# The mixer of a DeltaNet and Conformer block in another order: GLU projections first, q and k left un-normalised, decay products in column tiles, x turned un-normalised, projections one step at a time between the levels

**Profile.** One profiled execution on the slowest core, in us unless ns is written; L12 is line 12 of the kernel. 1 busy time (PEld: TensorE's weight loads), 2 busy tenths in 40 slices (PEclk: granted clock), 3 DMA queues, 4 the chain that ended last, 5 costly groups with the idle time before them and its releaser, 6 DMA issues.

```text
span 1240.6 us, 14139 instructions
## 1 busy us (share of the span) xinstructions
PE 1208.3 (97%) x5876; PEld 571.2 (46%) x5876; DVE 394.6 (32%) x925; ACT 161.0 (13%) x301; POOL 7.6 (1%) x27
## 2 busy tenths in 40 slices
PE   8999999999999999999999999999999999999997
PEld 6787888875533333333333333333333333333332
DVE  3485788242523121112221112312111122221112
ACT  2232100310111100010101001110000101001002
POOL 2000000000000000000000000000000000000000
PEclk9999988999999999999999999999999999999999
DMA  6322121189899999999999999999999999999996
GB/s 190 136 103 102 69 69 68 69 317 422 324 409 426 429 428 426 427 428 427 427 429 425 427 430 427 427 427 428 428 425 429 426 428 428 426 427 429 426 427 252
DMA packets 45777, 436.39 MB, mean 352 GB/s; under 512 B 6137, under 2 KB 6490, under 8 KB 20842
## 3 DMA queue, kind: packets, MB, share of 16 engines
q1 hardware_dynamic: 45570, 435.31, 84.2%
q10 hardware_dynamic: 136, 0.10, 0.1%
HBM read 434.35 MB, written 1.05 MB: 351 GB/s over the span
## 4 chain that ended last, share of the span: by engine, by line
PE 82%; DMA 12%; DVE 3%; ACT 1%; SPq 1%; issue 0%; DVEq 0%; ACTq 0%
PE psum L786 77%; DMA ring<-in_w_gate_up 12%; PE psum L1146 2%; PE psum L1115 1%; SPq L408 1%; PE psum L1121 1%; DVE ring L1542 1%; DMA acc<-in_x 0%; PE psum L807 0%; DVE ring L1403 0%; ACT ring L556 0%; DVE acc L1741 0%; DVE ring L1399 0%; PE psum L1053 0%; PE psum L843 0%
## 5 line engine op out<-in xcount | busy, mean ns | idle before, releaser
L786 PE MATMUL psum<-ring 128*64 128x512 f32 (+8 forms) x4872 | 1042.2, 524 | 20.4 <-DMA ring<-in_w_gate_up 9.6
L786 PEld LDWEIGHTS psum<-ring 128*64 128x64 f32 (+5 forms) x4872 | 469.6, 155 | 544.5 <-issue 483.7
L1678 DVE COPY ring<-psum 128x512 f32<-128x512 f32 x33 | 22.8, 691 | 508.4 <-PE psum L786 508.4
L705 ACT ACTIVATE ring<-psum 128x512 f32<-128x512 f32 x33 | 19.7, 598 | 384.5 <-PE psum L786 384.5
L1673 DVE TENSOR_TENSOR ring<-psum,gain 128x512 f32<-128x512 f32 x32 | 22.1, 692 | 144.3 <-PE psum L1115 144.3
L786 PE MATMUL psum<-acc,early 128*64 128x512 f32 x256 | 62.0, 605 | 0.0
L728 ACT ACTIVATE ring<-psum 128x512 f32<-128x512 f32 x33 | 19.7, 597 | 242.9 <-PE psum L786 242.9
L1471 DVE SCALAR_TENSOR_TENSOR ring<-ring,early 128x256 f32<-128x256 f32 x120 | 50.1, 478 | 0.8
L1686 DVE TENSOR_TENSOR ring<-psum,tabE 128x512 f32<-128x512 f32 x60 | 38.6, 686 | 28.4 <-PE psum L1146 28.4
L1146 PEld LDWEIGHTS psum<-ident,ring 128*128 128x128 f32 x264 | 28.3, 141 | 24.5 <-issue 24.5
L724 ACT ACTIVATE ring<-ring 128x512 f32<-128x512 f32 x32 | 20.2, 632 | 141.4 <-DVE ring L1689 141.4
(11 more groups left out here) (229 smaller groups left out, 404.1 us busy)
## 6 DMA issues: line engine op xcount, KB each, us to landing
ring<-in_w_gate_up SPq DMA_DIRECT2D x127, 2048.0 KB, 31.6
ring<-in_w_down SPq DMA_DIRECT2D x63, 2048.0 KB, 31.1
ring<-in_w_in SPq DMA_DIRECT2D x6, 2048.0 KB, 8.2
ring<-in_w_merge SPq DMA_DIRECT2D x4, 2048.0 KB, 8.1
ring<-in_w_out SPq DMA_DIRECT2D x2, 2048.0 KB, 13.9
ring<-in_w_conv_out SPq DMA_DIRECT2D x1, 2048.0 KB, 7.8
ring<-in_w_dn_out SPq DMA_DIRECT2D x1, 2048.0 KB, 8.2
ring<-in_w_gate_up SPq DMA_DIRECT2D x2, 1024.0 KB, 44.0
```

What stands on the lines that cost most here:

```text
L705: nc.scalar.activation(gu_s[:, 0:512].rearrange("p (four c) -> p four c", c=P), pb[0].rearrange("p (c four) -> p four c", c=P), ACT.Copy). ...
L786: return nc.tensor.matmul(o, l, r, start=a, stop=z, **kw)
L1678: V.tensor_copy(gu_s[:, 512:1024].rearrange("p (four c) -> p four c", c=P), pb[1].rearrange("p (c four) -> p four c", c=P)).then_inc(S["ev ...
```

**Starting point.**

- time, median of 3 runs: 1245.01 us (1244.95 to 1245.95)
- the profiled execution's own time: 1242.32 us
- its span: 1240.6 us
- TensorE busy: 1208.3 us, 97%
- VectorE busy: 394.6 us, 32%
- ScalarE busy: 161.0 us, 13%
- bytes moved by DMA: 436.39 MB, mean 352 GB/s
- mean granted TensorE clock: 0.992

**Reference program.**

```python
hn = rms_norm(h, norm_mix_g)
q_p, k_p, v_p, a_p, b_p, go_p, glu_p = split(hn @ w_in)   # 512, 512, 512, 4, 4, 512, 1024 columns
q, k, v = split(silu(causal_depthwise_conv(concat(q_p, k_p, v_p), conv_qkv_w)))   # 4 taps
q = l2_norm(q) * 128 ** -0.5        # per head of 128 channels
k = l2_norm(k)
beta = sigmoid(b_p)
g = -exp(a_log) * softplus(a_p + dt_bias)
o = chunked_gated_delta_rule(q, k, v, g, beta)   # a triangular solve per chunk, state over the chunks
o = rms_norm(o, dn_norm_g) * silu(go_p)
y_a = o @ w_dn_out
u = (glu_p + b_glu)[..., :512] * sigmoid((glu_p + b_glu)[..., 512:])
u = causal_depthwise_conv(u, conv_dw_w) + conv_dw_b     # 31 taps
y_b = silu(layer_norm(u)) @ w_conv_out + b_conv_out
gates = sigmoid(hn @ w_merge + b_merge)                 # 2048 columns
x = x + (gates[..., :1024] * y_a + gates[..., 1024:] * y_b) @ w_out
out = rms_norm(x + moe(rms_norm(x)))                    # 32 experts, top 4
```

**Patch.** The GLU blocks are projected first, then k, q, v, the output gate and the merge gates. x is transposed as it is, half by half, while its squares are summed; the reciprocal roots are spread over the partitions by products of ones with a diagonal, and VectorE applies them with the gain when it copies the turned x. q and k are not normalised: k's reciprocal sum of squares is folded into beta and with it into the decay matrix and the decayed k, the square root of it plus epsilon scales v, and for q a term of its squares stands in for epsilon in the norm of the output, where q's scale cancels. The decay and beta columns come from eight products in four column tiles of 32, summed by a second small product. Between the small products of the levels one step (one of the eight products) of a projection is placed at a time, and VectorE serves the short convolutions of v and single taps between them. The layer norm of the wide convolution and the head norms stand ahead of the last projections. The norm-gain transpose, kD and kB copies, weight-load halves and semaphores around this are changed with it and cut here.

```diff
...
-GB0, GA0, GO0, MG0 = 12, 16, 20, 24
+GB0, GA0, KP0, QP0, VP0, GO0, MG0 = 0, 4, 8, 12, 16, 20, 24
+ROW_OF = {KP0: K0, QP0: Q0, VP0: V0}
...
-                c0 = [0, HW_, 2 * HW_, 3 * HW_ + 2 * H + HW_ + 512, 3 * HW_ + 2 * H + HW_, 3 * HW_ + 2 * H][g]
+                c0 = [3 * HW_ + 2 * H + HW_ + 512, 3 * HW_ + 2 * H + HW_, HW_, 0, 2 * HW_, 3 * HW_ + 2 * H][g]
...
-            keep_warm(9, 2 * P, 7)
-            pe.wait_ge(s_const, 4)
-            pe.wait_ge(s_rows, 16 * 10)
-            nc.tensor.transpose(pb[0][:, 0:N_COLS], rowsA[0:N_COLS, :], ident[0:N_COLS, 0:N_COLS]).then_inc(s_ptr, 1)
-            nc.tensor.transpose(pb[1][:, 0:WIDE * CT], rowsB[0:WIDE * CT, :], ident[0:WIDE * CT, 0:WIDE * CT]).then_inc(s_ptr, 1)
-            keep_warm(7, 2 * P, 7)
-            pe.wait_ge(s_cols, 2)
-            for k in range(KT):
-                if k == 0:
-                    pe.wait_ge(s_xn, 3)
-                for n, c0 in UNITS:
-                    src = xmn[0:META, k * P:(k + 1) * P] if n == META else xn[:, (c0 - META) // P, k * P:(k + 1) * P]
-                    last = nc.tensor.transpose(pb[k][:, c0:c0 + n], src, ident[0:n, 0:n])
-                last.then_inc(s_ht, 1)
-            pe.wait_ge(s_ha, KT // 2)
-            pe.wait_ge(s_hv, KT // 2)
+            keep_warm(5, 2 * P, 6)
+            pe.wait_ge(s_const, 6)
+            pe.wait_ge(s_nm, 16)
+            nc.tensor.transpose(pb[7][:, 480:480 + KT], rowsN[0:KT, :], ident[0:KT, 0:KT]).then_inc(s_ptr, 1)
+            pe.wait_ge(s_meta, 16)
+            turn_x(META, 0, xm[0:META, :], True)
+            pe.wait_ge(s_x, 16)
+            turn_x(P, META, acc[:, 0, :], False)
+            mm(pb[7][:, 288:416], ones, ones)
+            pe.wait_ge(s_x1, 16)
+            turn_x(P, META + P, acc[:, 1, :], False).then_inc(s_ht, 1)
+            for _ in range(6):
+                mm(pb[7][:, 288:416], ones, ones)
+            pe.wait_ge(s_ss, 5)
+            mm(pb[0][:, SEQ:SEQ + META], ones[0:META, :], dg[0:META, 0:META])
+            mm(pb[0][:, SEQ + META:SEQ + META + P], ones, dg[:, META:META + P]).then_inc(s_ht, 1)
+            mm(pb[1][:, SEQ:SEQ + P], ones, dg[:, META + P:SEQ]).then_inc(s_ht, 1)
...
-            def project(i, between=lambda k: None):
-                if i >= PROJ_BANKS:
-                    freed(i - PROJ_BANKS)
-                g = i // 4
-                wait_mixw(pe, g)
-                _, w = mix_group(g)
+            nxt, step_k = [0], [0]
+            def fill_one(until=N_PROJ):
+                i, k = nxt[0], step_k[0]
+                if i >= until:
...
+                if i == 0:
+                    pe.wait_ge(s_hv, k + 1)
+                    if k == KT // 2:
+                        wait_mixw(pe, 0)
+                _, w = mix_group(i // 4)
                 c0 = META if i >= GO0 else 0
-                for k in range(KT):
-                    last = mm(pb[i % PROJ_BANKS][:, 0:SEQ - c0], w[:, k, (i % 4) * P:(i % 4 + 1) * P], hnT[:, k, c0:SEQ],
-                              k == 0, k == KT - 1)
-                    between(k)
-                last.then_inc(s_proj, 1)
...
-            def l2_sum(i):
-                if i >= 4:
-                    pe.wait_ge(s_l2r, i - 3)
-                mm(pb[3 + i % 4][:, 0:SEQ], ones[:, :], tmpB[:, i % H, :]).then_inc(s_l2, 1)
...
+                last = mm(pb[i % PROJ_BANKS][:, 0:SEQ - c0], w[:, k, (i % 4) * P:(i % 4 + 1) * P], hnT[:, k, c0:SEQ], k == 0, k == KT - 1)
+                if k == KT - 1:
+                    last.then_inc(s_proj, 1)
+                    nxt[0] += 1
+                step_k[0] = (k + 1) % KT
+            def project_up_to(i):
+                for _ in range(KT * (i - nxt[0]) - step_k[0]):
+                    fill_one()
...
-            def decay_sum(u):
-                n, c0 = UNITS[u]
-                def part(k):
-                    last = mm(pb[7][0:n, 2 * H * u:2 * H * (u + 1)], hnT[:, k, c0:c0 + n], wab[:, k, :], k == 0, k == KT - 1)
-                    if k == KT - 1:
-                        last.then_inc(s_abm, 1)
...
+            for k in range(KT):
+                j = k % 4
+                last = mm(pb[6][32 * j:32 * (j + 1), 0:SEQ], wab[:, k, :], hnT[:, k, :], k < 4, k >= 4)
+            last.then_inc(s_abm, 1)
+            project_up_to(GA0 + 3)
+            pe.wait_ge(s_pd, 1)
+            pe.wait_ge(s_cols, 4)
             for u, (n, c0) in enumerate(UNITS):
-                pe.wait_ge(s_gbc, u + 1)
-                for h in range(H):
-                    last = mm(heads(3 + u, n)[:, h, :], gbc[0:n, u, h, :], tri[0:n, 0:n])
-                last.then_inc(s_gr, 1)
+                last = mm(pb[6][0:n, SEQ + 2 * H * u:SEQ + 2 * H * (u + 1)], part_sums[:, c0:c0 + n], pick)
...
-                pe.wait_ge(s_bbc, u + 1)
-                for h in range(H):
-                    last = mm(beta_rows(u)[:, h, :], bbc[0:n, u, h, :], ident[0:n, 0:n])
-                last.then_inc(s_brow, 1)
...
             for l in range(N_LVL):
-                pe.wait_ge(s_lyv, solved)
                 for u in lvl_units[l]:
                     n, _ = UNITS[u]
+                    pe.wait_ge(s_lyv, solved_at[u])
                     for h in range(H):
-                        last = mm(small_at(u, "x")[:, h, 0:n // 2], aT[0:n, u, h, 0:n], half(inv[0:n, u, h, 0:n], l, 0))
+                        last = mm(small_at(u, "x")[:, h, :], aT[0:n, u, h, 0:n], half(inv[0:n, u, h, 0:n], l, 0))
+                        if h == 1 and u > 0:
+                            fill_one()
                     last.then_inc(s_lx, 1)
-                fill(1)
+                    fill_one()
                 for u in lvl_units[l]:
                     n, _ = UNITS[u]
                     nx += 1
                     pe.wait_ge(s_lxv, nx)
                     if l > 0 and 4 << l <= n:
                         for h in range(H):
-                            mm(small_at(u, "y")[:, h, 0:n // 2], invT[0:n, u, h, 0:n], half(xlv[0:n, u, h, 0:n], l, 0))
+                            mm(small_at(u, "y")[:, h, :], invT[0:n, u, h, 0:n], half(xlv[0:n, u, h, 0:n], l, 0))
+                            if h == 3 or h == 1 and u > 0:
+                                fill_one()
                     for h in range(H):
-                        last = mm(small_at(u, "yt")[:, h, 0:n // 2], xlv[0:n, u, h, 0:n], half(invT[0:n, u, h, 0:n], l, 1))
+                        last = mm(small_at(u, "yt")[:, h, :], xlv[0:n, u, h, 0:n], half(invT[0:n, u, h, 0:n], l, 1))
+                        if h == 1 and u > 0:
+                            fill_one()
                     last.then_inc(s_ly, 1)
-                solved += len(lvl_units[l])
-                if l % 2 == 0:
-                    fill(1)
-            fill(N_PROJ)
+                    fill_one()
+                    solved += 1
+                    solved_at[u] = solved
+                if l == 1:
+                    queries()
+                if l == 3:
+                    turn_values(0)
+                    turn_values(1)
+                if l == 4:
+                    turn_values(2)
+            project_up_to(MG0 + 3)
             pe.wait_ge(s_lyv, solved)
+            pe.wait_ge(s_kta, 12)
+            pe.wait_ge(s_kbd, 24)
...
-            fill(1, N_PROJ)
+            project_up_to(MG0 + 4)
...
-            pe.wait_ge(s_uc, CT)
-            for c in range(CT):
-                last = mm(pb[5][:, 0:TOK], ones[:, :], ucT[:, c, :], c == 0, c == CT - 1)
-            last.then_inc(s_lm, 1)
-            fill(1, N_PROJ)
+            project_up_to(MG0 + 5)
...
+            project_up_to(MG0 + 6)
+            output(1)
+            for h in range(H):
+                last = mm(heads(4)[:, h, :], kD[:, 1, h, :], vn[:, h, :])
+            last.then_inc(s_su, 1)
+            project_up_to(MG0 + 7)
+            pe.wait_ge(s_sv, H)
+            new_values(2)
+            head_squares(1)
+            project_up_to(MG0 + 8)
+            output(2)
+            project_up_to(MG0 + 9)
+            head_squares(2)
+            project_up_to(MG0 + 10)
+            pe.wait_ge(s_uc, CT)
+            for c in range(CT):
+                last = mm(pb[7][:, 0:TOK], ones[:, :], ucT[:, c, :], c == 0, c == CT - 1)
+            last.then_inc(s_lm, 1)
+            project_up_to(MG0 + 11)
             pe.wait_ge(s_lsq, 1)
             for c in range(CT):
                 last = mm(pb[6][:, 0:TOK], ones[:, :], scr3[:, c, :], c == 0, c == CT - 1)
             last.then_inc(s_lv, 1)
-            fill(1, N_PROJ)
-            output(1)
-            for h in range(H):
-                last = mm(heads(4)[:, h, :], kD[:, 1, h, :], vn[:, h, :])
-            last.then_inc(s_su, 1)
-            fill(1, N_PROJ)
-            pe.wait_ge(s_sv, H)
-            new_values(2)
-            head_squares(1)
-            fill(1, N_PROJ)
-            output(2)
+            project_up_to(N_PROJ)
...
+            v.wait_ge(s_x1, 16)
```

(184 more changed lines are left out.)

488 lines of the change are left out of this document (211 added, 277 removed).

**Effect.** New time over old: 0.9748, so faster.

| | before | after |
|---|---|---|
| time, median of 3 runs | 1245.01 us | 1213.91 us (1212.39 to 1215.56) |
| span of the profiled execution | 1240.6 us | 1212.2 us |
| TensorE busy | 1208.3 us, 97% | 1187.0 us, 98% |
| VectorE busy | 394.6 us, 32% | 371.7 us, 31% |
| mean granted TensorE clock | 0.992 | 0.998 |

The ratio of the times is 0.9748, 95% interval 0.9726 to 0.977: 31.1 us faster. The three executions of the kernel after lie between 1212.4 and 1215.6 us, so a difference of another kernel to it is uncertain by 1.5 us.

The account below looks back on a forecast made before the run. TensorE was taken to bound the mixer, and DMA the expert stage, kept at 913 us. Gains of 6 (start), 8 (removed work), 6 (levels) and 5 us (gaps) sum to 25 us: 1220 us, 8 times in 10 between 1210 and 1236 us.

Parts of the forecast that it names:

- A microsecond saved in the mixer arrives at the end: Mixer ahead of the DMA-bound expert stage: time taken off TensorE's path there should shorten the whole almost in full.
- Start: Before the first projection: projections would begin at 11 to 12 us instead of 17.50 us, 6 us won.
- Removed work: TensorE in the mixer: norm sums worth 3.7 us, turned beta rows 2, decay products 2 to 3; about 8 us won.
- The price of one product: TensorE products of 272 columns in the mixer: 32 instructions, taken as 16 products, take 14.90 us, 0.47 us each.
- Levels: From 121.7 to 222 us: single projection steps between small products win back half the low-clock and idle loss, 6 us.
- Gaps of the decay chain and the closing norms: TensorE idles 2.6 us and 2.7 us behind these two chains; running them under projections wins 5 us.
- The way to the other side: Levels wait for VectorE and TensorE's clock falls: 5 us a level, 35 us, 1255 us; slower by over 0.2%: 0.07.

**Why the prediction was right, and where a size was off.**

The forecast was 1220 us in a range of 1210 to 1236 us; 1213.91 us was measured. The main cause of the outcome is that the mixer's TensorE stream, which sets when the expert stage can begin, became 28.8 us shorter (327.2 to 298.4 us from the start to the first work behind the routing) while the expert stage kept its length (913.4 and 913.8 us). Two parts of it are the largest, and both were tested. One is the order of work in the seven levels that build the inverse: in the kernel before, with both engines' orders of the levels changed and nothing else, the levels took 90.3 us instead of 100.3 us, and the time fell from 1243.8 to 1232.3 us. The other is the products that TensorE no longer makes: with those of the norms and of beta put back, then those of the decay columns, the stretches that hold them grew by 6.6 us and, at the same clock, by 4.2 us.

- **A microsecond saved in the mixer arrives at the end.** Right. With the removed products put back unread the kernel took 1220.75 us, 6.8 us more than 1213.91 us, for products of 6.6 us.
- **Start, forecast 6 us.** Right: the projections begin 5.4 us earlier, at 12.06 us instead of 17.50 us. No run tests this part by itself, and it varies: in the kernel with the decay products put back the start came at 14.12 us, where the products ahead of it took twice as long up to 10.8 us.
- **Removed work, forecast 8 us.** Too small. The norm and beta products gave 6.6 us (forecast 5.7 us). The decay products gave 4.2 us (forecast 2 to 3 us): with them put back the stretch up to the turning of k took 63.2 instead of 60.7 us, although that kernel lost nothing there to the clock and the kernel after lost 1.7 us. The price of one product, 0.47 us, was right, but not the count beside it: the 14.90 us of the row are 64 instructions and 32 products, not 32 and 16.
- **Levels, forecast 6 us.** This is the term that was most mis-sized: "With single steps of projections between the small products I expect half of that back", that is half of some 12 us of low clock and idle time. Nearly all of it came back. In the kernel before with both orders changed as many TensorE instructions took 90.3 us instead of 100.3 us, at a granted clock of 1.00 instead of 0.91 and with 0.6 us of idle time instead of 2.9 us. In the kernel after the clock is 1.00 too, and the idle time 1.7 us. The step also named only half of the cause, TensorE's single steps. Alone in the kernel before they made it slower, 1255.7 us, because TensorE waited 9.7 us for masks behind 12 taps that VectorE still ran in one piece. VectorE's taps spread alone changed nothing (1242.9 us). Only both together gave the gain. That the range held does not show the step right: the kernel after had VectorE's order changed as well.
- **Gaps of the decay chain and the closing norms, forecast 5 us.** Right by the traces: TensorE's waits there were 1.6 + 1.0 us in the decay chain and 2.7 us at the closing norms, and are gone but for 0.7 us, so 4.6 us. No run tests this part.
- **What no term held.** The kernel after has a new fall of the clock at 30 us, with granted clocks of 0.78 and 0.80 over two stretches of 4 us. It gives 1.7 us back.
- **The way to the other side, waits and a low clock in every level, 35 us and 1255 us.** It did not happen in the kernel after. The danger is real but smaller. The single steps with VectorE's old order brought waits in six of seven levels and 13 us in the kernel before; that its time, 1255.7 us, is the figure forecast here is chance. The steps in one piece cost the kernel after 9.7 us (1223.6 us), about 5 us of it by waits and 5 us by one fall of the clock.

The parts, 5.4 + 6.6 + 4.2 + 10.0 + 4.6 - 1.7, make 29.1 us, beside the 28.4 us between the profiled spans and the 31.1 us between the medians. The kernel before varies by 5 us between executions (1240.5 to 1246.0 us, with mean clocks from 0.994 to 0.989), so the parts cannot be closed more tightly. The two profiles divide the 28.8 us in another way that agrees: TensorE's idle time ahead of the expert stage fell from 13.1 to 5.9 us (314.1 us of 327.2 us busy, then 292.5 of 298.4 us), the loss to the low clock from 9.0 us (100.3 x 0.09) to 1.7 us, and the remaining 14 us are work that TensorE no longer does.

**What to carry to other kernels.**

Where two engines hand small pieces back and forth, filler work has to be cut on both sides to the same grain: in the kernel before one engine's fine filler beside the other's coarse filler was worse than coarse on both (1255.7 against 1243.8 us) or no better (1242.9 us), and the gain came only with both (1232.3 us). A busy share of 1 in a stretch is no proof that it runs at full speed; read the granted clock in short stretches, since three falls in the levels cost 9 us, nearly as much as the removed products. Here work that left the engine that bounds a serial prologue was worth its full length, 6.6 us of products and 6.8 us of time, although the long stage behind it is bound by DMA.

**What the runs showed of the hardware.**

- In the levels of the kernel before the clock fell to its lower level three times after waits of TensorE of nearly 1 us beside small products (0.96 us at 154 us), and stayed there the first time for some 7 us of full work, with a granted clock of 0.50 in each stretch of 2 us from 156 to 162 us. But such a wait is neither enough nor needed. Waits of 0.9 and 0.8 us in the levels of the kernel after brought no fall, nor did waits of 1.6 us in the decay chain and 2.4 us at the closing norms of the kernel before. The fall at 30 us in the kernel after came with TensorE busy without a gap. The Trainium skill (TensorE: Matmul & The Clock Gate, Why this matters for your kernels) advises against long idle gaps between bursts of products, lest the throughput drop in mid-kernel. The traces agree only in part: here the clock fell after waits of 1 us and without any, and a wait of 2.4 us brought no fall.
- Executions of one kernel can differ by over 10 us, and the clock goes with it: 1250.6 us at a mean granted clock of 0.995 and 1263.2 us at 0.984, with single steps in the kernel before. With both orders changed four executions lay within 1.5 us.
- Eight float32 products of 272 columns in four column tiles took 1.1 us, against 3.7 us for eight ordinary ones.
